# Linear attention's rank-16 gate product spread over four column groups of the array

### What is the reference?

```python
def gla_mixer(x, s0, wq, wk, wv, wg1, wg2, bg, wr, gn, wo):
    ...
    q = (x @ wq)...
    k = (x @ wk)...
    v = (x @ wv)...
    # wg1: (1024, 16), wg2: (16, 512)
    logg = jax.nn.log_sigmoid(((x @ wg1) @ wg2 + bg).astype(f32)).reshape(b, l, GLA_HEADS, GLA_DK) / GLA_TAU
    ...
```

### Which lines change?

The first gate product writes 32 output columns instead of 16 (`wg1` twice side by side), in one of four column groups of the array, by the channel tile modulo 4. So PSUM holds 128 rows: four partial sums over two channel tiles each, every one twice. VectorE scales all 128 rows by `rstd` and 0.5. The second product takes 128 rows of weights (`wg2` eight times down the rows), and its sum over the rows folds the partial sums. The order of the loops is turned, the half outside and the channel tile inside. `wg2` is loaded by eight transfers instead of one, and the scaled `wg1` is written to a place of its own, twice as wide.

```diff
--- before.py
+++ after.py
@@ -139,8 +139,10 @@
         g_lo = nc.alloc_sbuf_tensor_at("g_lo", [P, KF, TOK], F32R, offset=mix_at)
         wsp = nc.alloc_sbuf_tensor_at("wsp", [P, SPLITS, 2, KF2 * P], F32R, offset=mix_at + 4 * KF * TOK)
         assert KF * TOK + SPLITS * 2 * KF2 * P <= 17664
-        wg2_sb = sil[0:RANK, 1, 0:GH * DK]
-        lowr = sil[0:RANK, 0, :]
+        GATE_GROUPS = P // 32
+        wg2_sb = sil[:, 1, 0:GH * DK]
+        lowr = sil[:, 0, :]
+        assert 2 * RANK == 32
         acc = ctx.enter_context(nc.psum_tensor("acc", [P, 8, 512], F32))
 
         def acc2(bank):
@@ -219,6 +221,8 @@
         kd4_b = part(M1 + 4 * ST, 2 * P).rearrange("p (r k) -> p r k", r=2)
         kd4 = part(M1 + KD * TOK, P)
         assert M1 + 4 * ST + 2 * P <= M1 + KD * TOK and M1 + KD * TOK + P <= KF * TOK
+        wg1_two = part(KD * TOK, KD * 2 * RANK).rearrange("p (k a r) -> p k a r", k=KD, a=2)
+        assert KD * TOK + KD * 2 * RANK <= M0
         v4 = part(KD * TOK, DV)
         o4 = part(KD * TOK + DV, DV)
         q4_flat = big[:, 20:22, :].rearrange("p k t -> p (k t)")
@@ -511,7 +515,8 @@
         N_CONST = 38
         OUT_BANKS = (0, 2, 4, 6, 0, 2, 4, 6)
         GLA_BANKS = (0, 2, 0, 2, 0, 2, 4, 6)
-        VEC_FOX = 32 + 16 * (1 + P // FH)
+        VEC_GLA = 16 * (1 + P // RANK)
+        VEC_FOX = VEC_GLA + 16 * (1 + P // FH)
 
         block = ctx.enter_context(nc.Block())
 
@@ -566,7 +571,8 @@
 
                     sp.wait_ge(blk_done, t.blk - KD)
                 sp.dma_start(wg1_sb[:], gla_wg1[j].rearrange("(k p) r -> p k r", p=P)).then_inc(vec_in, 16)
-                sp.dma_start(wg2_sb, gla_wg2[j]).then_inc(vec_in, 16)
+                for r in range(P // RANK):
+                    sp.dma_start(wg2_sb[r * RANK:(r + 1) * RANK, :], gla_wg2[j]).then_inc(vec_in, 16)
                 load_split(w_view(gla_wq[j]), GH)
                 load_split(w_view(gla_wk[j]), GH)
                 load_split(w_view(gla_wr[j]), KD)
@@ -1096,10 +1102,13 @@
 
                 pe.wait_ge(wgg_done, j + 1)
                 pe.wait_ge(acc_out[0], t.out[0])
-                for k in range(KD):
-                    for h in range(2):
-                        last = pe.matmul(acc[0:RANK, h, 0:HALF], wg1_sb[:, k, :], xT[:, k, HALVES[h]],
-                                         start=(k == 0), stop=(k == KD - 1))
+                for h in range(2):
+                    for k in range(KD):
+                        g = k % GATE_GROUPS
+                        last = pe.matmul(acc[32 * g:32 * (g + 1), h, 0:HALF],
+                                         wg1_two[:, k].rearrange("p a r -> p (a r)"),
+                                         xT[:, k, HALVES[h]], start=k < GATE_GROUPS, stop=k >= KD - GATE_GROUPS,
+                                         skip_group_check=True, tile_position=(0, 32 * g))
                 last.then_inc(acc_full[0], 1)
                 t.use(0)
                 pe.wait_ge(acc_out[0], t.out[0])
@@ -1820,10 +1829,12 @@
             def gla(j):
                 b0, s0 = t.blk, t.split
                 stage_start(3 * j, 0, i_hi, (3 * j - 1, 3, hT) if j else None)
-                dve.wait_ge(vec_in, 32 + (VEC_FOX if j else 0))
+                dve.wait_ge(vec_in, VEC_GLA + (VEC_FOX if j else 0))
                 at = 12 * j * KD
-                dve.tensor_tensor(wg1_sb[:], wg1_sb[:], vecs[:, at:at + KD].rearrange("p (k r) -> p k r", r=1)
-                                  .to_broadcast([P, KD, RANK]), ALU.mult).then_inc(wgg_done, 1)
+                dve.tensor_tensor(wg1_two, wg1_sb[:].rearrange("p k (a r) -> p k a r", a=1)
+                                  .to_broadcast([P, KD, 2, RANK]), vecs[:, at:at + KD]
+                                  .rearrange("p (k a r) -> p k a r", a=1, r=1).to_broadcast([P, KD, 2, RANK]),
+                                  ALU.mult).then_inc(wgg_done, 1)
                 for n in range(2 * GH):
                     if n + 2 >= RING:
                         low((n + 2) % RING, KD, s0 + n + 3)
@@ -1832,7 +1843,8 @@
                 t.split += KD
                 t.blocks(2 * GH, uses=2)
                 dve.wait_ge(acc_full[0], t.full[0] + 1)
-                dve.tensor_tensor(two(lowr), acc[0:RANK, 0:2, 0:HALF], two(rstd[0:RANK, :]), ALU.mult)\
+                dve.scalar_tensor_tensor(out=two(lowr), in0=acc2(0), scalar=0.5, in1=two(rstd[:]),
+                                         op0=ALU.mult, op1=ALU.mult)\
                    .then_inc(acc_out[0], 1)
                 t.use(0)
                 b0 = t.blk
```

### Where does the old version spend its time?

How to read it: one execution, slowest core, us unless ns; L and a number is a source line. 1 busy time by engine, 2 the same in 40 slices (tenths; PEclk the granted TensorE clock), 3 DMA queues, 4 the chain that set the end, 5 groups by cost and what they waited for, 6 DMA issues and landing times.

```text
span 3261.4 us, 63803 instructions
## 1 busy us (share of the span) xinstructions
PE 3076.5 (94%) x26875; PEld 2842.8 (87%) x26875; DVE 1351.0 (41%) x1976; ACT 1065.5 (33%) x1543; POOL 173.7 (5%) x274
## 2 busy tenths in 40 slices
PE   7998999999999999889999997899999999899998
PEld 7887999999966666689999993789999897899998
DVE  3546444333451211254442443464432454644422
ACT  3433222232275444442222321532222343322222
POOL 1001000014000000010000100010000100100001
PEclk9999999999989999899999999999999999999999
DMA  4233323323215999823333224123232223322331
GB/s 115 59 104 110 91 84 97 89 67 78 78 59 204 368 391 389 307 65 90 90 96 89 75 79 116 58 71 88 85 102 81 65 59 97 120 87 84 100 89 46
DMA packets 479761, 377.11 MB, mean 116 GB/s; under 512 B 27945, under 2 KB 440030, under 8 KB 479612
## 3 DMA queue, kind: packets, MB, share of 16 engines
q1 hardware_dynamic: 466544, 358.22, 34.6%
q10 hardware_dynamic: 11020, 16.22, 1.4%
q0 software_dynamic: 2048, 0.53, 0.2%
HBM read 348.81 MB, written 17.26 MB: 112 GB/s over the span
## 4 chain that ended last, share of the span: by engine, by line
PE 84%; DVE 6%; ACT 5%; SPq 2%; POOL 2%; issue 1%; DMA 0%; ACTq 0%; POOLq 0%; DVEq 0%
PE acc L881 64%; PE acc L1431 3%; PE acc L1400 2%; SPq L722 2%; PE acc L1472 2%; PE acc L913 2%; DVE h_lo L1733 1%; POOL xT L861 1%; ACT mix L2814 1%; DVE yT L1701 1%; PE acc L992 1%; DVE big L1761 1%; PE acc L1415 1%; PE acc L1453 1%; DVE wsp L1685 1%
## 5 line engine op out<-in xcount | busy, mean ns | idle before, releaser
L1685 DVE TENSOR_TENSOR wsp<-ring,wsp 128x1024 fp32r<-128x1024 f32 (+1 forms) x360 | 467.3, 1299 | 1130.3 <-ACT wsp L2441 1130.3
L881 PE MATMUL acc<-h_hi,wsp 128*128 128x272 f32 x5376 | 895.6, 288 | 3.2 <-ACT rstd L2498 3.2
L881 PE MATMUL acc<-h_lo,wsp 128*128 128x272 f32 x4320 | 895.3, 289 | 0.0
L2441 ACT ACTIVATE wsp<-ring 128x1024 fp32r<-128x1024 f32 (+1 forms) x360 | 401.7, 1117 | 1402.2 <-PE acc L881 1329.3
L881 PEld LDWEIGHTS acc<-h_hi,wsp 128*128 128x128 f32 x5376 | 756.9, 188 | 3.5 <-issue 3.5
L881 PEld LDWEIGHTS acc<-h_lo,wsp 128*128 128x128 f32 x4320 | 683.8, 190 | 0.0
L881 PE MATMUL acc<-i_hi,wsp 128*128 128x272 f32 x2560 | 437.3, 292 | 16.2 <-DVE wsp L1685 8.6
L881 PE MATMUL acc<-g_hi,wsp 128*128 128x272 f32 x2640 | 439.5, 288 | 0.0
L881 PEld LDWEIGHTS acc<-i_hi,wsp 128*128 128x128 f32 x2560 | 368.5, 192 | 18.5 <-issue 13.0
L881 PEld LDWEIGHTS acc<-g_hi,wsp 128*128 128x128 f32 x2640 | 371.7, 189 | 0.0
L881 PE MATMUL acc<-g_lo,wsp 128*128 128x272 f32 x1320 | 272.1, 288 | 0.0
(11 more groups left out here) (410 smaller groups left out, 3100.1 us busy)
## 6 DMA issues: line engine op xcount, KB each, us to landing
ring<-in_ffn_w SPq DMA_DIRECT2D x176, 512.0 KB, 3.8
mix<-in_cache_fox_v SPq DMA_DIRECT2D x96, 512.0 KB, 9.3
mix<-in_cache_fox_k SPq DMA_DIRECT2D x92, 512.0 KB, 8.6
ring<-in_ffn_w SPq DMA_DIRECT2D x64, 704.0 KB, 4.6
big<-in_cache_fox_k SPq DMA_DIRECT2D x32, 512.0 KB, 7.9
big<-in_cache_fox_v SPq DMA_DIRECT2D x32, 512.0 KB, 12.6
ring<-in_conv_w SPq DMA_DIRECT2D x24, 512.0 KB, 4.3
mix<-big SPq DMA_DIRECT2D x128, 67.4 KB, 2.1
```

Of the source, the lines that this page charges most:

```text
L881: last = pe.matmul(acc[:, bank + h, 0:HALF], wsp[:, s, w, k * P:(k + 1) * P], rhs[:, k0 + k, h * HALF:(h + 1) * HALF], start=start and k = ...
L1685: dve.tensor_tensor(wsp[:, s, 1, 0:tiles * P], ring[:, slot, 0:tiles * P], wsp[:, s, 0, 0:tiles * P], ALU.subtract).then_inc(wlo_done, 1)
L2441: act.activation(wsp[:, slot % SPLITS, 0, 0:tiles * P], ring[:, slot, 0:tiles * P], ACT.Copy)\
```

### What were the times without the change?

| | us |
|---|---|
| median of 3 runs | 3269.14 |
| lowest, highest run | 3266.11, 3276.01 |
| the profiled execution: its time, its span | 3263.0, 3261.4 |
| TensorE busy (94% of the span) | 3076.5 |
| VectorE busy (41%) | 1351.0 |
| ScalarE busy (33%) | 1065.5 |
| chain that ended last: TensorE 84%, VectorE 6%, ScalarE 5% | |
| mean granted TensorE clock (share of full speed) | 0.972 |

### What did the forecast say?

The prediction took TensorE to bound the kernel, with the gate on the chain of waits in both linear-attention layers. From 3269.1 us it took 8.8 for earlier scaling and 3 for the clock: 3257 us, range 3248 to 3267.

### Did it help?

Change in run time: -0.45%.

The changed kernel takes 3255.49 us (median of 5 runs, 3251.63 to 3257.34), against 3269.14 us before (five runs too, 3266.11 to 3276.01): ratio 0.9955, 95% interval 0.9941 to 0.9969, so 10 to 19 us less. The profiled execution of it took 3254.11 us with a span of 3252.5 us, 8.9 us under the span of before.

A forecast was written before the change was run, and what follows sets the result against it.

The forecast's parts named there:

- The main step: Gate of both linear-attention layers: VectorE's scaling, begun at 89.10 us, moves 4.4 us earlier, 8.8 us for two layers.
- the clock's share: Behind the gate: full TensorE clock more likely than not, about 2 us kept per layer, 4 in all, 3 counted.
- the price of the extra loads: Ahead of the first wq block: seven more wg2 loads cost SyncE about 1.06 us each, 7.4 us, expected hidden.
- the start of the kernel: Ahead of the first gate product: slack expected to hide the extra loads; no term for a later start in the sum.
- The size of the first product: First gate product: 32 records in four column groups take about 2 us instead of 7.51, 5.5 us less.
- Only what VectorE can use counts: Scaling behind the first product: VectorE evicts the last k block until 84.68 us, so it moves by only 4.4 us.
- Rows are free for the time of one matmul: Second gate product gets more rows, not columns, and keeps its time; the scaling stays at 0.71 us.
- a discount for the chance that the clock falls: Clock term behind both gates: 3 us counted of the 4 us that could be kept in all.
- What keeps the clock up: TensorE at the gate: with all four groups and all rows in use, the clock should more likely than not stay up.
- The sum: Whole kernel: 3269.1 less 8.8 for the scaling and 3 for the clock gives 3257 us.
- The likeliest case of the forecast: Whole kernel: faster by over 0.3%, chance 0.55, against 0.39 within 0.3% and 0.06 slower.
- The way to the other side: Gate: no overlap at 272 columns, scaling still near 89 us; late wq blocks add some 3 us at the start: 3272 us.

### Why was the prediction right, and where its steps were off?

The prediction was 3257 us (3248 to 3267), faster; 3255.49 us was measured, and 3256.87 us in ten further runs. The main step, the earlier scaling, held; three sizes were off (the clock's share, the price of the extra loads, the start of the kernel), and the total owes something to luck, as said below.

**The main cause.** Each linear-attention layer is rid of 4.5 us of waiting between the first gate product and its scaling: the product takes 2.04 us in four column groups where it took 7.51 in one, and the scaling on VectorE starts 3.04 us after the product's start instead of 7.54. With the product kept in one group (128 columns wide, 7.50 us, the scaled `wg1` four times larger, all else as in the changed kernel) the kernel took 3270.99 us against 3268.1 before, ratio 1.0006 (0.9996 to 1.0015): without the shorter product no gain is left in the timed runs. In the trace the earlier scaling makes 9.0 of the 11.9 us that the two layers gain.

**The size of the first product: right.** It was put at about 2 us from another product of this kernel, in FoX, that ran 16 records in four groups in 0.64 us, against 8 full-width ones in 1.09 us. It measured 2.04 us. The Trainium skill, TensorEngine Tiling (Array Packing), section Key Properties, says that different tiles of the array can load weights and multiply in parallel. The trace agrees: 2.04 us against 7.50 for the same 32 records, and still 2.08 us when the loops send two matmuls in a row to one group.

**Only what VectorE can use counts: right.** The prediction let 4.4 of the 5.5 us count, because VectorE evicts the last k block until 84.68 us and can't scale earlier. Measured: the product shrank by 5.47 us, the scaling came 4.5 us earlier against the product's start, in both layers, and stood directly behind that eviction.

**Rows are free for the time of one matmul: right.** The second product with 128 rows takes 3.93 us (3.99 and 3.93 in the two layers with 16), and the scaling of 128 rows 0.71 us (0.71 with 16).

**The clock: direction right, its share sized too high for each layer, its total met by luck.** The prediction said that the half-speed stretch (granted clock 0.55 over 6 us) would more likely than not go, worth 2.5 us of TensorE's time, of which about 2 us would be kept in each layer, and counted 3 us for both together.

The clock did stay at 1.00, and the two `wr` blocks behind the gate took 12.29 us instead of 14.53, so TensorE's price was 2.2 us, near the 2.5. Counted from the start of the first product, the sixth `wr` block came 5.87 us earlier in layer 0, and 1.36 us earlier in the run with the clock restored but the product still 7.50 us long. The earlier scaling (4.50 us) and this 1.36 us make up all but 0.01 of the 5.87. So 1.36 us is what the clock gave there, not 2. At the third `wr` block nearly nothing of it was left (28.28 before, 28.18 in that run), because TensorE, done sooner, waited 2.0 us for VectorE's running sums and the weights behind them. The rest came back later, as ScalarE could start its exponentials sooner and a wait of 1.35 us further on vanished. In layer 3 of that run even this was lost, since the clock fell 29 us after the product's start (0.57 over 2632 to 2636 us). In the changed kernel the same subtraction gives 1.5 us in layer 3 (6.01 less 4.50), so 2.9 us for both layers against the 3 counted. But 3 was 4 less a discount for the chance that the clock falls. It did not fall, so 4 was due by the prediction's own terms; the discount and the share sized too high cancelled, and that is luck.

**What keeps the clock up: argued with two causes, one was shown.** The prediction put it on all groups and all rows being in use. With the four groups kept but the scaling and the second product left at 16 rows (which leaves out three of the four partial sums), the granted clock fell to 0.51 within that product, which then took 6.42 us instead of 3.93; each layer gained 2.8 to 3.0 us instead of 5.9 to 6.0, and the kernel took 3261.14 us, ratio 0.9984 (0.9972 to 0.9997). So the grouping alone, without the full rows, would have been worth half. The clock fell in, or right behind, the second product in all four gates with 16 rows (two in the kernel before, two here) and stayed up through the second product and the two blocks behind it in all eight with 128 rows. Whether the wider first product is needed for this too, no run shows: none has 128 rows behind a first product of 16 columns. The Trainium skill, TensorE: Matmul & The Clock Gate, section HAM oscillation, ascribes falls of the clock to idle gaps between matmuls. The two kernels compared here have the same gap ahead of the second product (1.75 and 1.76 us) and differ in its rows (16 and 128), so in this case the measurement adds the rows to the idle time.

**The extra loads: hidden, as forecast, and cheaper.** Seven more loads were put at 7.4 us ahead of the first `wq` block. All eight took 4.28 us, 3.2 more than the one, and nothing waited for `wq`: the only wait for a load ahead of the gate product is for weights of the convolution (12.0 us before, 12.8 after). The gate product of the first layer does start later than in the trace of before, by 0.95 and 0.69 us in two traces of the changed kernel. But it does so by 0.50 us with a single load and by 0.48 us in another kernel with eight, so this is not the loads. With one trace of before it stays open how much of it is scatter. The forecast had put nothing down for it.

**The sum.** The two layers gain 5.87 + 6.01 = 11.9 us by the trace, and 11.8 us were predicted (8.8 + 3). The timed ratios are 0.9955 (0.9941 to 0.9969) and, with more runs, 0.9969 (0.9959 to 0.9978), that is 14.7 and 10.1 us. The trace's 11.9 us lies in both intervals. The span of the profiled execution shrank by 8.9 us only, since the head started later and the clock fell in other places too; 25 runs of the kernel before spread from 3263.03 to 3275.77 us. The likeliest case of the forecast, faster by over 0.3%, was met at 0.45% and, in the longer series, just at 0.31% with an interval (0.22 to 0.41%) that reaches below it.

**The way to the other side** (the groups don't overlap at 272 columns, 3272 us) did not happen; the run with a single group, which took 3270.99 us, shows about what it would have cost.

### What carries over to other kernels?

A product with few output columns can be spread over column groups along its contraction, and a product that follows can fold the partial sums by repeating its weights down the rows, at no time of its own (3.93 us with 128 rows, 3.99 with 16). Here these full rows also kept TensorE's clock up; without them about half of the gain was lost. What such a change is worth is read from the engine that takes the result: here 4.5 of 5.5 us, as VectorE was busy until then. A faster clock on TensorE behind it is worth only what the engines that feed the next blocks let through: here 1.4 of 2.2 us in the first layer.

### What was not expected of the hardware?

- The granted clock did not go by idle time alone: 16 rows in the second product, with the same 1.75 us gap ahead of it, brought it from 1.00 to 0.51 within the product; with 128 rows it stayed at 1.00 through this product and the two blocks behind it, in both layers of each of the four traces with full rows (gaps of 1.72 to 1.76 us in three of them, 0.82 in the fourth).
- Two matmuls in a row on one column group did not undo the overlap: 2.08 us against 2.04 when the groups alternate (one trace, both layers).
- The run-to-run scatter goes with the clock: the kernel before took 3263.03 us with a mean granted clock of 0.972 and 3275.77 us with 0.967, the run with 16 rows 3256.00 us with 0.972 and 3272.62 us with 0.964. A gain of some us in a trace of one execution has to be read from the stage and not from the span.
